# Loading x with channels on the partitions, without transposes, in the projection stage of a linear-attention layer

## What was changed

x comes from the host with its channels on the partitions. Its square is taken by ScalarE in one instruction, the eight channel groups are added up by GpSimd (VectorE for the first block), the sum is split in two and added over the partitions by two matmuls with a matrix of ones, which leaves each token's sum on all partitions. ScalarE makes the reciprocal root of it, VectorE scales the first four channel groups and GpSimd the other four. ScalarE and VectorE then form h from x itself. The transposes H0 to H3 are gone, and one turn R, which holds the sums, takes their place; the steps stand at other places in the order of each engine.

```diff
-    next_h = [] if b == OWN else ["H0", "H1", "H2", "H3"]
+    next_h = [] if b == OWN else ["R"]
-TURN_BY_ACT = ("H0", "H2", "VT0", "KT1")
+TURN_BY_ACT = ("R", "VT0", "KT1")
...
+        def sum_channels(eng, b):
+            x = h_raw[:, b % 2, :, :]
+            eng.wait_ge(squared, b + 1)
+            for n, half in enumerate((4, 2, 1)):
+                if n:
+                    eng.wait_ge(ss_step, 5 * b + n)
+                eng.tensor_tensor(x[:, 0:half, :], x[:, 0:half, :], x[:, half:2 * half, :], ALU.add).then_inc(ss_step, 1)
+            eng.wait_ge(ss_step, 5 * b + 3)
+            eng.tensor_copy(h_hi[:, b % 2, 0, :], x[:, 0, :]).then_inc(ss_step, 1)
+            eng.wait_ge(ss_step, 5 * b + 4)
+            eng.tensor_tensor(h_lo[:, b % 2, 0, :], x[:, 0, :], h_hi[:, b % 2, 0, :], ALU.subtract).then_inc(ss_step, 1)
...
 SyncE
             for g in range(4):
                 sp.dma_start(wst[g][:, :, :], t["w_mod"][g]).then_inc(wmod_in[g], 16)
-                if g == 3:
+                if g == 2:
                     sp.dma_start(xt[:, :, :], x_at[0]).then_inc(x_in, 16)
...
-                    sp.wait_ge(turn_full, turn_no(b - 1, "H3"))
+                    h_formed(sp, b)
                     sp.dma_start(xt[:, :, :], x_at[b + 1]).then_inc(x_in, 16)
...
 TensorE
+            def sum_squares(b):
+                pe.wait_ge(ones_done, 1)
+                pe.wait_ge(ss_step, 5 * (b + 1))
+                turn_free(b - 1, "R")
+                bank = turn_bank(b - 1, "R")[:, 0:BT]
+                pe.matmul(bank, ones_r[:, :], h_hi[:, b % 2, 0, :], start=True, stop=False)
+                pe.matmul(bank, ones_r[:, :], h_lo[:, b % 2, 0, :], start=False, stop=True).then_inc(turn_full, 1)
...
                 job(b, "K0")
                 job(b, "K1")
+                job(b, "V0")
+                job(b, "V1")
                 if b < OWN:
-                    turn_h(b, 0)
-                    turn_h(b, 1)
-                job(b, "V0")
-                if b < OWN:
-                    turn_h(b, 2)
-                    turn_h(b, 3)
-                job(b, "V1")
+                    sum_squares(b + 1)
                 job(b, "S0")
...
 ScalarE
+            def square(b):
+                act.wait_ge(x_in, 16 * (b + 1))
+                ...
+                act.activation(h_raw[:, b % 2, :, :], xt[:, :, :], ACT.Square).then_inc(squared, 1)
+            def root(b):
+                act.wait_ge(turn_full, turn_no(b - 1, "R"))
+                act.activation(rstd(b), turn_bank(b - 1, "R")[:, 0:BT], ACT.Ln, scale=1.0 / D, bias=eps[:, :]).then_inc(turn_act, 1)
+                turn_gone(act, b - 1, "R")
+                act.activation(rstd(b), rstd(b), ACT.Exp, scale=-0.5).then_inc(rstd_done, 1)
+            def form_h(b, g):
+                act.wait_ge(xs_back if g >= 2 else xs_front, b + 1)
+                for k in (2 * g, 2 * g + 1):
+                    ...
+                    ins = act.activation(h_raw[:, b % 2, k, :], xt[:, k, :], ACT.Identity, scale=gain[:, s, k:k + 1], bias=mod[:, k, s:s + 1])
...
             for b in range(NBLK):
-                if b < OWN:
-                    stats(b + 1)
                 silu(b, "K0")
+                if b < OWN:
+                    square(b + 1)
...
-                if b < OWN:
-                    split_h(b + 1)
                 ln_exp()
+                if b < OWN:
+                    root(b + 1)
...
+                if b < OWN:
+                    form_h(b + 1, 0)
                 norm(b, "K0")
+                if b < OWN:
+                    form_h(b + 1, 2)
                 norm(b, "K1")
+                if b < OWN:
+                    split_h(b + 1)
                 act.wait_ge(turn_full, turn_no(b, "VT0"))
                 act.activation(recb[:, 0, R_V:R_V + 512], turn_bank(b, "VT0")[:, :], ACT.Copy).then_inc(turn_act, 1)
...
 VectorE
             def scale_x(b):
                 dve.wait_ge(rstd_done, b + 1)
-                for i in range(TB):
-                    ins = dve.tensor_scalar(xt[:, i, :], xt[:, i, :], rstd[:, i:i + 1], None, ALU.mult)
-                ins.then_inc(xs_done, 1)
+                dve.tensor_tensor(xt[:, 0:4, :], xt[:, 0:4, :], rows(rstd(b), 4), ALU.mult).then_inc(xs_front, 1)
+            def form_h(b, g):
+                dve.wait_ge(xs_front, b + 1)
+                dve.wait_ge(xs_back, b + 1)
+                ...
...
+                narrow(0)
                 if b < OWN:
-                    add_mods(2)
+                    scale_x(b + 1)
+                narrow(1)
...
                 dve.tensor_copy(blrT[0:32, :], turn_bank(b, "LR")[0:32, 0:BT]).then_inc(turn_dve, 1)
                 if b < OWN:
-                    rest_h(b + 1)
+                    form_h(b + 1, 1)
+                    form_h(b + 1, 3)
                     add_mods(2)
...
                 dve.tensor_copy(recb[:, 1, R_V:R_V + 512], turn_bank(b, "VT1")[:, :]).then_inc(turn_dve, 1)
+                if b < OWN:
+                    rest_h(b + 1)
+                    add_mods(2)
                 dve.wait_ge(turn_full, turn_no(b, "KT0"))
...
 GpSimd
+            def scale_x(b):
+                pool.wait_ge(rstd_done, b + 1)
+                pool.tensor_tensor(xt[:, 4:8, :], xt[:, 4:8, :], rows(rstd(b), 4), ALU.mult).then_inc(xs_back, 1)
+            scale_x(0)
+            for b in range(NBLK):
+                squares(b, "K0")
+                if b < OWN:
+                    sum_channels(pool, b + 1)
+                squares(b, "K1")
+                if b < OWN:
+                    scale_x(b + 1)
```

More of the change, by code:

```diff
@@ L178 @@
 JOB_SEQ = [(b, j) for b in range(NBLK) for j in jobs(b)]
-TURN_SEQ = [(-1, f"H{g}") for g in range(4)] + [(b, n) for b in range(NBLK) for n in turns(b)]
-TURN_BY_ACT = ("H0", "H2", "VT0", "KT1")
+TURN_SEQ = [(-1, "R")] + [(b, n) for b in range(NBLK) for n in turns(b)]
+TURN_BY_ACT = ("R", "VT0", "KT1")
 EVAC_SEQ = [(b, j) for b, j in JOB_SEQ if kind(j) in ("B", "BKT", "BQT", "Z", "G")]
@@ L253, in stage_project @@
         sq_hi, ones_r = sb("sq_hi", [P, 2, 512], F32R), sb("ones_r", [P, P], F32R)
-        xt = sb("xt", [P, TB, D])
+        xt = sb("xt", [P, KD, BT])
         ext_t = h_raw[:, 1 - OWN % 2, :, :].rearrange("p k n -> p (k n)").rearrange("p (t n) -> p t n", t=TB)
-        ext_tok = xt
+        ext_tok = xt[:, :, :].rearrange("p k n -> p (k n)").rearrange("p (t n) -> p t n", t=TB)
         convc = sb("convc", [P, NBLK, 3 * 12])
@@ L260, in stage_project @@
         gain = sb("gain", [P, 2, KD])
-        ss = sb("ss", [P, TB])
-        rstd = sb("rstd", [P, TB])
         small = sb("small", [P, TB, 48])
@@ L293, in stage_project @@
         turn_full, turn_act, turn_dve = sem("turn_full"), sem("turn_act"), sem("turn_dve")
-        ss_done, rstd_ln, rstd_done, xs_done = sem("ss_done"), sem("rstd_ln"), sem("rstd_done"), sem("xs_done")
+        squared, ss_step, rstd_done, xs_front, xs_back = sem("squared"), sem("ss_step"), sem("rstd_done"), sem("xs_front"), sem("xs_back")
+        h_act, h_dve = sem("h_by_act"), sem("h_by_dve")
         h_split, h_done = sem("h_split"), sem("h_done")
@@ L298, in stage_project @@
         block = ctx.enter_context(nc.Block())
-        tokens = lambda ap: ap.rearrange("(t p) d -> p t d", p=P)
-        x_at = [tokens(t["ctx"])] + [tokens(t["x_chain"][s]) for s in range(SLOTS)] + [tokens(t["x_own"])]
+        x_at = [t["ctx_t"]] + [t["x_chain_t"][s] for s in range(SLOTS)] + [t["x_own_t"]]
         rec_v = rec.rearrange("(b t) p n -> b p t n", t=TB)
@@ L316, in stage_project, with h_formed @@
         gates_before = lambda b: 6 * b + min(max(b - 1, 0), SLOTS)
+        def sum_channels(eng, b):
[9 more added lines that the diff above has]
+            eng.tensor_tensor(h_lo[:, b % 2, 0, :], x[:, 0, :], h_hi[:, b % 2, 0, :], ALU.subtract).then_inc(ss_step, 1)
+        rstd = lambda b: h_raw[:, b % 2, KD - 1, :]
+        def h_formed(eng, b, half=1):
+            eng.wait_ge(h_act, 2 * b + half + 1)
+            eng.wait_ge(h_dve, 2 * b + half + 1)
         def job_gone(eng, b, j):
@@ L352, in _ @@
                     sp.wait_ge(row_full, 4)
-                if p == 2:
-                    sp.wait_ge(turn_full, turn_no(-1, "H3"))
+                if p == 3:
+                    h_formed(sp, 0)
                     sp.dma_start(xt[:, :, :], x_at[1]).then_inc(x_in, 16)
@@ L423, in _ @@
         def _(pe):
[L425 to L431, removed]
             def turn_free(b, n):
@@ L490, in l2_sums, with mod_rows_of @@
                 pe.matmul(PL[i % 2][:, :], ones_r[:, :], sq_lo[:, i % 2, :], start=False, stop=True).then_inc(l2_full, 1)
-            turn_h(-1, 0)
-            turn_h(-1, 1)
+            def mod_rows_of(g):
+                pe.wait_ge(wmod_in[g], 16)
+                for k in range(KD):
+                    mm = pe.matmul(PA[g][0:2, :], silu_c[:, :, k], wst[g][:, k, :], start=k == 0, stop=k == KD - 1)
+                mm.then_inc(row_full, 1)
+            pe.wait_ge(silu_v, 3)
+            for g in range(3):
```

(89 more changed lines are left out.)

## The program it belongs to

```python
def rmsnorm(x, w):
    return x * lax.rsqrt(jnp.mean(x * x, axis=-1, keepdims=True) + EPS) * w

def modulate(h, shift, scale):
    return h * (1.0 + scale) + shift

h_x = modulate(rmsnorm(x, attn_norm), sh1, sc1)        # x: 2048 x 1024, float32
h_c = modulate(rmsnorm(ctx, attn_norm), csh1, csc1)    # ctx: 256 x 1024
p = h @ w_in                                           # 1024 x 3632, then a convolution,
                                                       # SiLU, l2 norms, gates, two scans per direction,
                                                       # w_out, and a SwiGLU of width 2816
```

## Where the time went without the edit

| what | value |
| --- | --- |
| time, median of 3 runs | 1126.91 us (1119.36 to 1132.71) |
| the profiled execution's own time | 1124.5 us |
| its span (slowest core; all cores 1109.5 to 1122.7) | 1122.7 us |
| TensorE matmuls (PE) busy | 1003.5 us, 89% |
| VectorE (DVE) busy | 631.9 us, 56% |
| ScalarE (ACT) busy | 527.1 us, 47% |
| GpSimd (POOL) busy | 221.0 us, 20% |

### One profiled run, no edit

How to read it: one execution, slowest core, us unless ns; L and a number is a source line. 1 busy time by engine, 2 the same in 40 slices (tenths; PEclk the granted TensorE clock), 3 DMA queues, 4 the chain that set the end, 5 groups by cost and what they waited for, 6 DMA issues and landing times. The chain is left out here.

```text
span 1122.7 us, 19048 instructions; the slowest of 8 cores (1109.5 to 1122.7 us)
## 1 busy us (share of the span) xinstructions
PE 1003.5 (89%) x7266; PEld 880.2 (78%) x7266; DVE 631.9 (56%) x1361; ACT 527.1 (47%) x1110; POOL 221.0 (20%) x344
## 2 busy tenths in 40 slices
PE   5799999999999999979886698978897979999996
PEld 1397989889898898969675587867687539999995
DVE  0385556565555655336187677674566464555554
ACT  0545344343444434164253689878741343444442
POOL 0020202102020120202231480778432000000000
PEclk9898999999999999999897699989899889999998
DMA  9844362525336142455386244211152904455430
GB/s 279 268 130 122 114 185 64 186 62 175 118 119 207 53 175 84 171 179 201 134 253 189 72 133 123 88 57 58 41 178 65 289 29 151 169 184 209 171 131 38
DMA packets 57963, 158.58 MB, mean 141 GB/s; under 512 B 6769, under 2 KB 34193, under 8 KB 51218
## 3 DMA queue, kind: packets, MB, share of 16 engines
q1 hardware_dynamic: 57874, 157.38, 43.1%
HBM read 126.01 MB, written 31.34 MB: 140 GB/s over the span
## 5 line engine op out<-in xcount | busy, mean ns | idle before, releaser
L471 PE MATMUL acc<-h_hi,first_r 128*128 128x256 f32 x640 | 120.9, 289 | 3.6 <-DVE h_lo_r L757 3.6
L478 PE MATMUL acc<-w_hi_r,h_hi 128*128 128x512 f32 (+1 forms) x320 | 115.6, 361 | 0.0
L478 PE MATMUL acc<-w_hi_r,h_lo_r 128*128 128x512 f32 (+1 forms) x320 | 113.7, 355 | 0.0
L478 PE MATMUL acc<-w_lo_r,h_hi 128*128 128x512 f32 (+1 forms) x320 | 113.3, 354 | 0.0
L969 POOL TENSOR_TENSOR sq<-ytmp 128x512 f32<-128x512 f32 x20 | 23.3, 1163 | 425.2 <-ACT ytmp L629 425.2
L471 PEld LDWEIGHTS acc<-h_hi,first_r 128*128 128x128 f32 x640 | 103.3, 197 | 4.0 <-DVE h_lo_r L757 4.0
L2617 PE MATMUL ga<-h_hi,gu_hi 128*128 128x256 f32 x352 | 100.2, 285 | 4.0 <-DVE h_lo_r L2759 4.0
L2617 PE MATMUL ga<-h_lo_r,gu_hi 128*128 128x256 f32 x352 | 100.2, 285 | 0.0
L2617 PE MATMUL ga<-h_hi,first_r 128*128 128x256 f32 x352 | 100.0, 284 | 0.0
L629 ACT ACTIVATE ytmp<-ytmp 128x512 f32<-128x512 f32 x38 | 24.0, 632 | 158.0 <-DVE ytmp L830 158.0
L471 PE MATMUL acc<-h_lo_r,first_r 128*128 128x256 f32 x320 | 92.1, 288 | 0.0
(11 more groups left out here) (334 smaller groups left out, 2475.3 us busy)
## 6 DMA issues: line engine op xcount, KB each, us to landing
records<-recb SPq DMA_DIRECT2D x9, 2832.0 KB, 11.2
first<-w_gate_up SPq DMA_DIRECT2D x22, 1024.0 KB, 6.1
mod_w<-w_mod_rest SPq DMA_DIRECT2D x128, 128.0 KB, 2.3
rin<-records SPq DMA_DIRECT2D x22, 512.0 KB, 4.0
wd<-w_down SPq DMA_DIRECT2D x22, 512.0 KB, 3.9
w_lo<-w_piece SPq DMA_DIRECT2D x4, 2048.0 KB, 15.2
xt<-x_chain SPq DMA_DIRECT2D x7, 1024.0 KB, 6.6
first<-records SPq DMA_DIRECT2D x22, 256.0 KB, 4.6
```

Source lines behind the costliest of these rows:

```text
L471: mm = pe.matmul(a[:, c * BT:(c + 1) * BT], w[:, k, at], h[:, k, :], start=k == 0 and n == 0, stop=k == KD - 1 and n == 2)
L478: mm = pe.matmul(a[:, 0:GROUP_COLS[g]], h[:, k, tok], w[:, k, :], start=k == 0 and n == 0, stop=k == KD - 1 and n == 2)
```

## Forecast, written ahead of the run

TensorE was taken to bound the projection stage: 11.1 us over eight blocks plus 1.2 us ahead of the first make 12.3 us. 1126.9 less 12.3 plus 2.5 us given back: likeliest 1117 us, range 1105 to 1130.

## Measured

The kernel now needs 0.63% less time.

Over 19 runs each the changed kernel took 1117.75 us (median) and the kernel before 1124.15 us; the ratio is 0.9937, 95% interval 0.9918 to 0.9957, which is 7 us less. The profiled execution took 1112.9 us, with a span of 1111.1 us (the eight cores 1104.6 to 1111.1, mean 1108.0; before 1109.5 to 1122.7, mean 1115.2).

The account below looks back on a forecast made before the run.

Parts of the forecast that it names:

- TensorE is the bound, and transposes cost 0.87 us for eight: Projection stage: TensorE hardly waits, so transposes leaving its queue shorten the end, 1.74 us for a block's sixteen.
- The two new matmuls cost 0.35 us: TensorE's queue, each block with a next one: two added 256-column matmuls with their switch, leaving 1.39 us net gain.
- Eight blocks give 11.1 us: Projection stage: net 1.39 us per block from transposes removed less matmuls added, over eight blocks.
- The first block starts 1.2 us earlier: Ahead of the first block: h no longer waits for the last transposes, saving about 1.2 of TensorE's 3.6 us wait.
- GpSimd's sums take about 5 us, end some 5 us before TensorE needs them, and cost no wait: Each block: sums follow the squares of K0, end some 5 us before V1, so turn R costs no wait.
- ScalarE's late copy of the turned bank VT0 gives back 0.3 us in each block, 2 to 3 us in all: Each block: ScalarE forms and rounds h before emptying VT0, when TensorE wants that bank for KT0; VectorE's copies come later.
- The own block was taken as unchanged: The core's own block, without a next one: the prediction gave it no term, neither gain nor loss.
- The strongest rival, GpSimd beside VectorE runs slower and TensorE waits for the keys: Scaling of x: late l2 norms, TensorE waits 2.5 us per block, 20 us against 12: 1135 us; no separate chance given.

## Looking back

### Why the prediction came out as it did

The main cause of the gain is that TensorE, which bounds the projection stage, no longer transposes x. With sixteen unread transposes put back into each block, the step from one of the seven middle blocks to the next rose from 46.00 to 47.73 us, where the kernel before had 47.5 us at best. Over eight blocks the transposes, less the two new matmuls, are worth 12.0 us. The whole is only 7.2 us faster (mean span of the cores), because the first block lost about 6 us against that saving and the core's own block 1.8 us.

The prediction named a time of 1117 us and the median was 1117.75. That this is so near is in part luck: it counted from a base of 1126.9 us where the comparison had 1124.15, and its gain was 9.8 us where about 7 us were measured. Point by point:

- **TensorE is the bound, and transposes cost 0.87 us for eight.** Right: 1.73 us for the sixteen of a block, measured by putting them back.
- **The two new matmuls cost 0.35 us.** Too much: from the start of the first of them to the next job's first matmul TensorE took 0.23 us (274.75 to 274.98 us in one block), and the step with all transposes put back is 0.23 us longer than the best one before.
- **Eight blocks give 11.1 us.** The six steps between blocks 1 and 7 alone gave 11.5 us. 6 x (1.73 - 0.23) = 9.0 us of it is the transposes. The other 2.5 us were not forecast: in the mean of the cores 2.0 us are waits ahead of the gate product, which fell from 4.4 to 2.4 us as VectorE's order changed, and most of the rest fits two cores that were at the lower clock for 3.4 us each in these blocks before, and none after.
- **The first block starts 1.2 us earlier.** 0.9 us.
- **GpSimd's sums take about 5 us, end some 5 us before TensorE needs them, and cost no wait.** They took 5.9 us, ended 2.9 us before, and cost no wait. h of the next block was complete 4.8 us ahead of its first matmul, where 4 us were forecast, and TensorE never waited for it.
- **ScalarE's late copy of the turned bank VT0 gives back 0.3 us in each block, 2 to 3 us in all.** This is the step that failed. In the middle blocks nothing was given back: in the one looked at, the copy ended at 289.3 us and TensorE came for the bank at 289.7. The loss sat in the first block instead, and was larger. The prediction took the times of a later block for all; but only in the first does VectorE split 4,096 columns of weights in 4.83 us ahead of V1's convolution, and the root now stands behind V1's silu. TensorE then waited 3.7 us ahead of the transposes LR for a narrowing that stood behind the scaling in VectorE's order, and 2.5 us more ahead of the second gate product for the bank of KT0, whose copy stood behind the subtraction. Behind the first of these waits it ran at the lower of its two clock levels for most of 3.6 us (granted clock 0.56). From the first K0 to LR of block 1 the kernel took 90.0 us where 86.9 less 3.0 us of transposes were due, 6.1 us lost: the waits had grown by 4.3 us (from 2.4 to 6.7) and the time at the lower clock by 4.5 us (from 10.4 to 14.9). With the narrowing and that copy put first in that block alone, 4.2 us came back; the whole then had a ratio of 0.9881 to the kernel before (0.9801 to 0.9960).
- **The own block was taken as unchanged.** It lost 1.8 us between the first gate product and the last transposes KT1. The wait there is for 2 MB of weights. Asked for when V1 was done instead of three jobs later, 13 us earlier, they brought the stretch from 11.9 to 8.3 us; the ratio was 0.9899 (0.9863 to 0.9936). It is shown that the weights set this wait; why they landed later than before, in an unchanged order of weight transfers, is open.
- **The strongest rival, GpSimd beside VectorE runs slower and TensorE waits for the keys.** The mechanism is there and the price is not. GpSimd's scaling took 3.42 us where two of its 512-element operations (1.04 us each) make 2.1 us, and the next operation of VectorE with both inputs in SBUF took 1.98 us instead of 0.17. TensorE's step was 46.0 us with it and without it, when VectorE scaled all of x.

### What to carry to other kernels

Work taken out of the queue of the engine that bounds a stage is worth its spacing in that queue, one to one, where that engine does not wait for something else meanwhile, and can be priced from two start times: 1.74 us were read off and 1.73 us measured. In the first block, where TensorE waited anyway, the same transposes put back cost 1.9 us instead of 3.5. A new dependency has to be budgeted in the block that has the most other work ahead of it, not in the typical one: here a short step that feeds the bound engine (0.2 us of narrowing) was placed behind a step that waits for a long chain, which was free seven times and cost 3.7 us and a lowered clock once. A wait put down to an engine is followed one more step back, to what that engine waited for: here ScalarE's wait of 4.95 us for a DMA stood behind the 4.0 us that the list called a wait for VectorE.

### What the runs showed of the hardware

Two element-wise operations with both inputs in SBUF, one on VectorE and one on GpSimd, did not slow each other in proportion, they took turns. In the changed kernel, where each scales half of x, both scalings started within 0.04 us of each other. VectorE's took 1.23 us, as it does alone (1.21 us for the other half on VectorE without GpSimd). GpSimd's took 3.42 us, 2.2 us beyond VectorE's end. VectorE's copy out of PSUM in that time took its usual 0.21 us, but the next operation with two SBUF inputs, of 16 elements, ended at 284.06 us, when GpSimd's did (284.03):

```profile
280.61 3.42 POOL L985 TENSOR_TENSOR xt<-xt,h_lo 128x1024 f32<-128x1024 f32 x1 [5.70 <-ACT h_lo L588]
```

The first block has another case: GpSimd's subtraction of 512 elements, 1.30 us in most blocks, took 5.36 us when it began 0.6 us behind VectorE's split of 4.83 us, and ended 1.2 us after it.

The Trainium skill, page "SBUF — State Buffer", section "Who interferes with whom", says that a VectorE instruction with two SBUF inputs contends with a GpSimd instruction that reads SBUF, and that the shared ports are an exclusive lock for the whole instruction, so that the loser blocks fully; the trace agrees, with 1.98 us against 0.17 us.

Forming h straight from x in SBUF took VectorE 0.395 us for 256 columns, from a turned PSUM bank 0.535 us; for ScalarE it was the other way round, 0.589 us against 0.551 us.
